# Decoder layer on eight cores: order of work at the recurrence's end and in the tail

## The diff under test

The copies of the states and the outputs' steps come ahead of the weight unit's split in the order of each engine. ScalarE's table load for the square root moves from behind the last gate's evacuation to behind the block's last split. Three instead of two of the tail's high parts are split in the recurrence's block. GpSimd's two low parts (units 1 and 8) go to VectorE. The splits beside the first eight transposed tiles are spread. Norm 0 does two low parts meanwhile instead of one. Norm 0 runs 4 warm-up matmuls instead of 11. The second residual's 8 matmuls move from before the first `out` unit to before the last two.

```diff
--- before.py
+++ after.py
@@ -332,7 +332,7 @@
-WARM_START, WARM_NORM = 19, 11
+WARM_START, WARM_NORM = 19, (4, 11)
@@ -1700,7 +1700,7 @@
 LENT_SCAN, LENT_LEVELS = 1, 3
 LENT_SLOTS = LENT_SCAN + LENT_LEVELS
-EARLY_TAIL = 2
+EARLY_TAIL = 3
 TILES_BEFORE = BEFORE // P
 AFTER_KEYS, AFTER_DIAGONAL = 1, 5
@@ -1755,10 +1755,10 @@
             order.append(("unit", unit))
             pieces.append(p)
             order.append(("whole", p))
+            if after is not None:
+                after(n)
             split(unit)
             unit += 1
-            if after is not None:
-                after(n)
     def values(block):
@@ -1977,10 +1977,6 @@
                         act.activation(V(p.index, t - 1), src, ACT.Copy, scale=tile_valid[:, t - 1:t]).then_inc(main_free, 1)
                 elif p.kind == "gate":
                     act.activation(K.gates[:, p.index * HALF:(p.index + 1) * HALF], src, ACT.Sigmoid).then_inc(main_free, 1)
-                    if p.index == GATE_BLOCKS + LATE_GATES - 1:
-
-                        act.wait_ge(pool_ready, 1)
-                        act.activation(rms[:, 0:1], eps[:, :], ACT.Sqrt)
             for n in range(EARLY, SLOTS):
                 split(n)
@@ -1989,6 +1985,9 @@
             for what, x in ORDER:
                 if what == "split":
                     split(x)
+                    if x == HGRN_UNITS - 1:
+                        act.wait_ge(pool_ready, 1)
+                        act.activation(rms[:, 0:1], eps[:, :], ACT.Sqrt)
                 elif what == "unit":
                     if x == 2:
                         act.activation(prods[:, :], K.hg[:, :], ACT.Sigmoid).then_inc(hg_sig, 1)
@@ -2045,7 +2044,6 @@
                     if h:
                         pool.wait_ge(turn_done, turn_at["keys", h - 1, 1] + 1)
                     pool.tensor_tensor(k_dec[:, :], decay[:, 0:BEFORE], decay[:, 1:BEFORE + 1], ALU.subtract).then_inc(k_made, 1)
-            tail_split_lo(pool, K, 1, W.hi[:, 1, :], W.lo[:, 1, :])
         @block.vector
         def _(dve):
@@ -2153,7 +2151,8 @@
             for h in range(HEADS):
                 dve.scalar_tensor_tensor(K.hgrn_out[:, head_cols(h)], ps[OUT[h % 2]][:, h // 2 * P:(h // 2 + 1) * P],
                                          inv_rms[:, h:h + 1], K.hg[:, head_cols(h)], ALU.mult, ALU.mult).then_inc(normed, 1)
-            tail_split_lo(dve, K, 0, W.hi[:, 0, :], W.lo[:, 0, :])
+            for u in range(2):
+                tail_split_lo(dve, K, u, W.hi[:, u, :], W.lo[:, u, :])
         @block.tensor
         def _(pe):
@@ -2307,21 +2306,13 @@
-GPSIMD_LO = (1, 8)
-
-
-def tail_split_lo(eng, K, u, hi, lo):
-    eng.wait_ge(K.tail_hi_ready, u + 1)
-    done = K.tail_lo_gpsimd if u in GPSIMD_LO else K.tail_lo_ready
-    eng.tensor_tensor(lo, tail_raw(K, u), hi.bitcast(F32), ALU.subtract).then_inc(done, 1)
+def tail_split_lo(dve, K, u, hi, lo):
+    dve.wait_ge(K.tail_hi_ready, u + 1)
+    dve.tensor_tensor(lo, tail_raw(K, u), hi.bitcast(F32), ALU.subtract).then_inc(K.tail_lo_ready, 1)
 def tail_wait_split(eng, K, u):
-
-    if u in GPSIMD_LO:
-        eng.wait_ge(K.tail_lo_gpsimd, GPSIMD_LO.index(u) + 1)
-    else:
-        eng.wait_ge(K.tail_lo_ready, u + 1 - len([x for x in GPSIMD_LO if x < u]))
+    eng.wait_ge(K.tail_lo_ready, u + 1)
 def tail_load(sp, K, u):
@@ -2488,14 +2479,10 @@
                     act.wait_ge(T_ready, k - 1)
                 act.activation(T_hi[:, k, :], ps[HG_TURN[k % 2]][:, k // 2 * P:(k // 2 + 1) * P], ACT.Identity,
                                scale=K.norm_g[:, k:k + 1]).then_inc(T_high, 1)
-                if k == KT // 2 - 1:
-                    split(EARLY_TAIL)
-                    split(EARLY_TAIL + 1)
-                if k == KT - 3:
-                    split(EARLY_TAIL + 2)
-            split(EARLY_TAIL + 3)
+                if k in (1, 3, 5):
+                    split(EARLY_TAIL + k // 2)
             act.activation(pT_hi[:, :, :], pT[:, :, :], ACT.Copy).then_inc(pT_high, 1)
-            for u in range(EARLY_TAIL + 4, SPLIT_SLOTS):
+            for u in range(EARLY_TAIL + 3, SPLIT_SLOTS):
                 split(u)
             for u in range(SPLIT_SLOTS, 2 * SPLIT_SLOTS - 2):
                 split(u)
@@ -2542,20 +2529,15 @@
         @block.gpsimd
         def _(pool):
-            def split(u):
-                tail_split_lo(pool, K, u, w_hi[u % SPLIT_SLOTS], w_lo[u % SPLIT_SLOTS])
-
             pool.wait_ge(pT_high, 1)
             pool.tensor_tensor(pT_lo[:, :, :], pT[:, :, :], pT_hi[:, :, :].bitcast(F32), ALU.subtract).then_inc(pT_ready, 1)
             for n, scale in enumerate((ALPHA, 2 * ALPHA)):
                 pool.tensor_scalar(eye[:, n, :], ident[:, :], scale, None, ALU.mult).then_inc(eye_ready, 1)
-            for u in GPSIMD_LO[1:]:
-                split(u)
         @block.vector
         def _(dve):
             def split(u):
-                if u < TAIL_UNITS and u not in GPSIMD_LO:
+                if u < TAIL_UNITS:
                     tail_split_lo(dve, K, u, w_hi[u % SPLIT_SLOTS], w_lo[u % SPLIT_SLOTS])
             def norm(n, banks, meanwhile):
@@ -2592,10 +2574,9 @@
                 dve.wait_ge(T_high, k + 1)
                 dve.scalar_tensor_tensor(T_lo[:, k, :], ps[HG_TURN[k % 2]][:, k // 2 * P:(k // 2 + 1) * P], K.norm_g[:, k:k + 1],
                                          T_hi[:, k, :].bitcast(F32), ALU.mult, ALU.subtract).then_inc(T_ready, 1)
-                if k == KT // 2 - 1:
-                    split(EARLY_TAIL)
-                    split(EARLY_TAIL + 1)
-            for u in range(EARLY_TAIL + 2, SPLIT_SLOTS):
+                if k % 2:
+                    split(2 + k // 2)
+            for u in range(2 + KT // 2, SPLIT_SLOTS):
                 split(u)
             for h in range(2):
@@ -2615,8 +2596,8 @@
                     split(MERGE_SPLITS)
             for u in range(MERGE_SPLITS + 1, NORM_SPLITS):
                 split(u)
-            norm(0, MIX, [NORM_SPLITS])
-            for u in range(NORM_SPLITS + 1, FIRST_SPLITS):
+            norm(0, MIX, [NORM_SPLITS, NORM_SPLITS + 1])
+            for u in range(NORM_SPLITS + 2, FIRST_SPLITS):
                 split(u)
             for what, x in mixer_splits():
                 if what == "split":
@@ -2687,16 +2668,16 @@
                     ins = pe.transpose(ps[bank][:, n * P:(n + 1) * P], src[:, (first + n) * P:(first + n + 1) * P], ident[:, :])
                 ins.then_inc(done, 1)
-            def residual(n, own, banks):
+            def residual(n, own, banks, opens):
                 pe.wait_ge(eye_ready, n + 1)
                 for k in range(KT):
-                    pe.matmul(ps[banks[k // 4]][:, k % 4 * P:(k % 4 + 1) * P], own(k), eye[:, n, :], start=(k % 4 == 0), stop=False)
+                    pe.matmul(ps[banks[k // 4]][:, k % 4 * P:(k % 4 + 1) * P], own(k), eye[:, n, :], start=opens and k % 4 == 0, stop=False)
             def turn_norm(n):
-                for _ in range(WARM_NORM):
+                for _ in range(WARM_NORM[n]):
                     pe.matmul(ps[NORMED[n][0]][:, :], T_hi[:, 0, :], T_hi[:, four(0), :], start=True, stop=True)
                 for x in range(4):
                     pe.wait_ge(xn_ready[x // 2], 2 * n + x % 2 + 1)
@@ -2713,7 +2694,7 @@
             embed_unit(0)
             pe.wait_ge(merged, 2)
             turn(MERGED[1], m, 4, 4, turned)
-            residual(0, lambda k: K.own_h[:, k * OWN:(k + 1) * OWN], MIX)
+            residual(0, lambda k: K.own_h[:, k * OWN:(k + 1) * OWN], MIX, True)
             by_unit("mix", rows_of, MIX, range(KT - 2), KT, M_PARTS, 4)
             by_half("mix", MIX, KT - 2, M_PARTS, 4)
             embed_unit(1)
@@ -2732,11 +2713,9 @@
                         ins = part(ORDER[u], rows_of(2 * x + z), IN[s % 2], z, (x, z) == (0, 0), (x, z) == (KT // 2 - 1, 1), lo_ready)
                     ins.then_inc(unit_used, 1)
                 else:
-                    if (s, x) == (0, 0):
-                        residual(1, lambda k: y[:, k, :], OUT)
                     pe.wait_ge(gT_ready, s + 1)
                     for h in range(2):
-                        ins = part(ORDER[u], (gT_hi[:, s % 2, x, :], gT_lo[:, s % 2, x, :]), OUT[h], h, False, False)
+                        ins = part(ORDER[u], (gT_hi[:, s % 2, x, :], gT_lo[:, s % 2, x, :]), OUT[h], h, (s, x) == (0, 0), False)
                     ins.then_inc(unit_used, 1)
             for what, x in mixer_steps():
@@ -2754,6 +2733,7 @@
                     ins.then_inc(g_turned, 1)
             s = FFN_STEPS - 1
+            residual(1, lambda k: y[:, k, :], OUT, False)
             pe.wait_ge(gT_ready, s + 1)
             for h in range(2):
                 for f in range(2):
@@ -2791,7 +2771,7 @@
         K.level_masks_dram, K.tile_valid_dram = drams["level_masks"], drams["tile_valid"]
         K.lb_logits_dram, K.norm_g_dram = drams["lb_logits"], drams["norm_g"]
```

(2 more changed lines are left out.)

## The computation

```python
h = LN_1(alpha*h + 0.5*SwiGLU_1(h))
h = LN_2(alpha*h + Mix(h))          # dilated-window attention and the HGRN2 recurrence,
                                    # each projected, gated, merged, one output projection
h = LN_3(alpha*h + 0.5*SwiGLU_2(h))
h = h + sigmoid(h W_pg) * (p W_pp)

# HGRN2: S_t = diag(f_t) S_{t-1} + k_t^T v_t, o_t = q_t S_t; RMS norm of each head, times silu(gate)
# shapes: D_MODEL 1024, D_FF 2816, 8 heads of 128, f32 throughout
```

## The kernel as it stood

| what | before |
|---|---|
| time, median of 3 | 1357.01 us (1354.71 to 1357.95) |
| the profiled execution's own time | 1353.49 us |
| its span, slowest core (core 2) | 1351.2 us |
| spans of the 8 cores | 1344.8 to 1351.2 us |
| TensorE busy | 1328.1 us, 98% |
| VectorE busy | 713.2 us, 53% |
| ScalarE busy | 582.3 us, 43% |
| GpSimd busy | 374.1 us, 28% |
| share of TensorE in the chain that ended last | 90% |
| share of VectorE in that chain | 4% |

### One profiled run, no edit

How to read it: one execution, slowest core, us unless ns; L and a number is a source line. 1 busy time by engine, 2 the same in 40 slices (tenths; PEclk the granted TensorE clock), 3 DMA queues, 4 the chain that set the end, 5 groups by cost and what they waited for, 6 DMA issues and landing times.

```text
span 1351.2 us, 17294 instructions; the slowest of 8 cores (1344.8 to 1351.2 us)
## 1 busy us (share of the span) xinstructions
PE 1328.1 (98%) x6618; PEld 1106.5 (82%) x6618; DVE 713.2 (53%) x948; ACT 582.3 (43%) x879; POOL 374.1 (28%) x279
## 2 busy tenths in 40 slices
PE   8999999999999999999999999999999999989997
PEld 7888888888888778888887988988888888867886
DVE  5745444544454255568675324324543442288996
ACT  5433333333334233367775324223532121376885
POOL 0555556555654033001005423222132000020000
PEclk9999999999999999999999999999999999999999
DMA  7231232222223884476954213113511012399990
GB/s 231 65 111 64 77 94 94 61 81 94 94 73 99 250 272 141 159 239 210 295 180 154 79 48 110 63 48 113 180 40 39 32 59 82 143 309 327 335 343 38
DMA packets 65440, 186.59 MB, mean 138 GB/s; under 512 B 8016, under 2 KB 18128, under 8 KB 65232
## 3 DMA queue, kind: packets, MB, share of 16 engines
q1 hardware_dynamic: 65216, 181.31, 41.0%
q10 hardware_dynamic: 144, 4.19, 1.0%
HBM read 173.42 MB, written 12.06 MB: 137 GB/s over the span
## 4 chain that ended last, share of the span: by engine, by line
PE 90%; DVE 4%; DMA 3%; ACT 1%; issue 1%; POOL 0%; SPq 0%; ACTq 0%; DVEq 0%
PE bank L1246 23%; PE bank L161 18%; PE bank L162 18%; PE bank L163 17%; PE bank L2654 2%; PE bank L2658 2%; PE bank L2655 2%; DMA ffn_lo_raw<-g_rows 2%; DVE hT_lo L2316 1%; PE bank L2227 1%; PE bank L2240 1%; DVE w_lo L2316 1%; PE bank L2201 1%; DMA ffn_x<-in_xT 1%; PE bank L1649 1%; PE bank L253 1%
## 5 line engine op out<-in xcount | busy, mean ns | idle before, releaser
L144 DVE TENSOR_TENSOR w_lo<-w_raw,w_hi 128x1024 fp32r<-128x1024 f32 x104 | 132.0, 1275 | 156.3 <-ACT w_hi L1184 124.8
L161 PE MATMUL bank<-w_hi,hT_hi 128*128 128x512 f32 x480 | 189.8, 395 | 2.9 <-DVE hT_lo L934 2.9
L163 PE MATMUL bank<-w_hi,hT_lo 128*128 128x512 f32 x480 | 187.1, 390 | 0.0
L162 PE MATMUL bank<-w_lo,hT_hi 128*128 128x512 f32 x480 | 186.9, 389 | 0.0
L1246 PE MATMUL bank<-hT_hi,w_hi 128*128 128x512 f32 (+2 forms) x448 | 160.3, 358 | 0.0
L1246 PE MATMUL bank<-hT_lo,w_hi 128*128 128x512 f32 (+2 forms) x448 | 158.2, 353 | 0.0
L1246 PE MATMUL bank<-hT_hi,w_lo 128*128 128x512 f32 (+2 forms) x448 | 157.5, 351 | 0.0
L161 PEld LDWEIGHTS bank<-w_hi,hT_hi 128*128 128x128 f32 x480 | 90.2, 188 | 21.5 <-issue 3.7
L163 PEld LDWEIGHTS bank<-w_hi,hT_lo 128*128 128x128 f32 x480 | 90.1, 188 | 19.2
L162 PEld LDWEIGHTS bank<-w_lo,hT_hi 128*128 128x128 f32 x480 | 90.2, 188 | 17.7
L1246 PEld LDWEIGHTS bank<-hT_hi,w_hi 128*128 128x128 f32 x448 | 84.4, 188 | 14.9 <-issue 4.6
(11 more groups left out here) (367 smaller groups left out, 2894.1 us busy)
## 6 DMA issues: line engine op xcount, KB each, us to landing
w_raw<-in_units SPq DMA_DIRECT2D x168, 512.0 KB, 5.1
ffn_out_raw<-in_units SPq DMA_DIRECT2D x50, 512.0 KB, 5.1
acc<-in_units SPq DMA_DIRECT2D x36, 512.0 KB, 14.4
more_raw<-in_units SPq DMA_DIRECT2D x36, 512.0 KB, 13.6
g_rows<-ffn_tiles SPq DMA_DIRECT2D x44, 256.0 KB, 3.9
ffn_lo_raw<-g_rows SPq DMA_DIRECT2D x22, 256.0 KB, 6.6
ffn_lo_raw<-g_rows SPq DMA_DIRECT2D x44, 128.0 KB, 4.2
acc<-in_x ACTq DMA_DIRECT2D x1, 4096.0 KB, 17.6
```

What stands on the lines that cost most here:

```text
L144: dve.tensor_tensor(self.lo[:, ring_slot(u), :], self.raw_place(u)[0], self.hi[:, ring_slot(u), :].bitcast(F32), ALU.subtract).then_inc(se ...
L161: pe.matmul(out, s_hi, m_hi, start=start and x == 0, stop=False, skip_group_check=onto)
L162: pe.matmul(out, s_hi, m_lo, start=False, stop=False, skip_group_check=onto)
L163: last = pe.matmul(out, s_lo, m_hi, start=False, stop=stop and x == n - 1, skip_group_check=onto)
```

## A guess before measuring

TensorE was taken to bound every touched stretch, with VectorE setting the pace of the gain: 1.2 + 1.2 + 1.8 = 4.2 us, less 0.85 for the residual, is 3.3 us, giving 1353.7 us (range 1350.8 to 1356.6).

## Timing with the edit

Change in run time: -0.43%.

| | before | after |
|---|---|---|
| time, median of 5 runs each | 1357.01 us (1354.71 to 1357.95) | 1350.41 us (1349.69 to 1353.90) |
| ratio | | 0.9957, 95% interval 0.9943 to 0.9972 |
| span of the profiled execution, slowest core | 1351.2 us (core 2) | 1348.0 us (core 0) |
| from the last scan to the end, by core | 294.6 to 294.8 us (5 cores), 296.2 to 296.3 us (3 cores) | 290.0 us (4 cores), 290.3 us (2), 290.8 to 290.9 us (2) |

A forecast was written before the change was run, and what follows sets the result against it.

The forecast's parts named there:

- The order at the recurrence's end: Recurrence's end: copying the last state first removes TensorE's 1.26 us wait; VectorE's next chain starts only some 0.4 us earlier.
- The move off GpSimd: Tail's start: VectorE takes over two low parts (2.4 us) and loses the slowdown beside GpSimd (1.9 us, some more later).
- The norm: First norm: VectorE's 1.28 us idle time fits one more low part, gaining 1.2 us; the shorter warm-up gains nothing.
- The gaps behind the norm: Behind the first norm: VectorE gains the gaps in which it waited for TensorE, 1.8 us.
- The residual: Second residual, 1.78 us: TensorE waits at its old place anyway; at the end it fills 0.93 us, adds 0.85 us.
- The way to slower: After the norm: fewer warm-up matmuls and a still TensorE cost clock, 3.4 us at 1.2 GHz; 1359 us, chance 0.06.
- the sum ahead of the merge: From the recurrence's end to the merge: about 1.2 us is left of the new order and the move off GpSimd.

## Review

### Why the time fell more than predicted

The prediction was a gain of 3.3 us, to 1353.7 us, within 0.3% as the likeliest case; measured were 1350.41 us and a ratio of 0.9957. The median lies 0.4 us below the range that was given, 1350.8 to 1356.6 us; the ratio, taken from the median before, gives 1351.2 us, inside it. The main cause is VectorE: from the RMS norm at the recurrence's end to the third step of the second SwiGLU it set the pace, and the change started this chain earlier and took idle time out of it at two places. From that third step to the last both kernels take 63.4 us. Counted from the last scan of the recurrence to the end, on cores at full clock, the kernel went from 294.7 to 290.0 us. With one part undone at a time:

| part undone | from the last scan to the end | what the part is worth |
|---|---|---|
| recurrence's order and the table load's place | 291.7 us | 1.7 us |
| spread of the splits in the tail's first projection, with the third early high part | 291.7 us | 1.7 us |
| first norm: second low part and short warm-up | 291.4 us | 1.4 us |
| residual's late place | 290.0 us | 0 (0.5 us where the clock fell in the norm) |
| low parts off GpSimd | 289.9 us, one core | -0.1 us |

The parts add up to 4.7 us, the measured difference. The rest up to the ratio's 5.8 us lies within its interval, 3.8 to 7.7 us; falls of the clock to 1.2 GHz go the same way. Where the clock fell in or behind the norm, 3 of 8 cores before and 2 after in the profiled executions, this time went from 296.2 to 290.3 us, 5.9 us.

Point by point:

- **The order at the recurrence's end: right mechanism, too small.** The prediction said that VectorE's next chain would start 0.4 us earlier, as the table load delays the last square. It does delay it (the square starts as the load ends), but the chain starts 1.4 us earlier. The one wait of 1.26 us ahead of the last head's output was counted, and not the earlier heads, where the same order cost 0.4 and 0.3 us (116.5 to 116.1 us from the scan to the first state, 10.1 to 9.7 us from there to the last).
- **The move off GpSimd: wrong.** The prediction gave the gain ahead of the merge to VectorE's low part no longer taking 3.10 us. With the parts back on GpSimd it took 3.07 us again, and on the core whose clock stayed the kernel lost nothing. The Trainium skill, "SBUF — State Buffer", section "SBUF: two separate sides", says that VectorE with two inputs in SBUF and GpSimd hold a shared pair of ports in turn, each for a whole instruction. The trace of this run agrees: GpSimd's instruction of 2.37 us ended at 1189.35 us and VectorE's 1.07 us later, about the length of one part alone, 1.22 us. But the 1.9 us that VectorE lost was paid back by the two parts of 1.15 us that GpSimd did for it; what counts is the sum on VectorE. The price that the prediction left out is another: with the parts on GpSimd TensorE waits 2.1 us for that slow part, and on two of the four cores the clock fell at its end, with 291.1 and 291.5 us against 289.9 us without a fall. The kernel before had no such fall in its profiled execution, so that this doesn't explain the gain.
- **The spread of the splits: missed.** The prediction has no term for it. With the third early high part, from which it was not separated, it is worth 1.7 us: bunched, VectorE and ScalarE waited for each other (0.95 us of VectorE's time), and VectorE's last four parts took 5.35 us in place of 4.93 us, as one of them ran beside an instruction of GpSimd's and took 1.76 us.
- **The norm: right in size, half wrong in cause.** The prediction gave 1.2 us to the second low part and nothing to the shorter warm-up. With both undone 1.4 us came back. At a steady clock it was 0.3 us with the low part alone undone and 0.2 us with the warm-up alone undone: either closes VectorE's idle time of 1.28 us.
- **The gaps behind the norm: too large.** 1.8 us were said for the time in which VectorE waited for TensorE there. From the norm's first output to the third low gated tile the time went from 32.8 to 31.1 us at full clock. 1.15 us of it is the low part that is done earlier, 0.6 us is left for the gaps.
- **The residual: wrong in sum.** The prediction had it cost 0.85 us at the end for nothing. At the end it costs 0.3 us, since the second norm's first statistics had waited for VectorE's low parts anyway, and it gave 0.3 us back in the early steps: with the residual put back there, the third low gated tile came 0.3 us later.
- **The way to slower: not seen.** Falls of the clock with 4 warm-up matmuls did come, on 2 of 8 cores (3 of 8 before, with 11), but they cost 0.3 us, as TensorE waits for VectorE in the steps behind them. With the residual still among these steps a fall cost 0.8 us, with one low part in the norm 1.3 us.

The step that failed most is the sum ahead of the merge: 1.2 us were said, and `mix` starts 3.0 us earlier. The norm and the gaps behind it were put at 3.0 us and are 2.0 us; the residual was put at a loss of 0.85 us, and is one of 0.3 us at the end. So 1.9 us too little stand against 1.0 us too much, and 0.6 us of loss that didn't come: in part the total of 3.3 us came as near to 4.7 us as it did by luck.

### What to carry to other kernels

With one engine at 98% and others at half, look for stretches in which the half-busy engine releases every wait of the busy one; there its idle times are the gain, and work moved on the busy engine can be nearly free, as the residual was here at a steady clock. An instruction slowed by its neighbour counts only if the slowed engine's sum of work grows, or if the wait behind it costs clock. Judge parts of 1 us by a stretch from a mark ahead of the change, since here the time in front of it varied by up to 7.7 us among cores with the same code.

### What the runs showed of the hardware

- Between the last scan and the second norm, on the cores kept, the clock fell with no single wait of TensorE above 2.1 us, and each time from 0.4 us before to 1.5 us behind the end of a wait of 1.3 us or more. In the norm it fell on 5 of 8 cores with one low part and 4 warm-up matmuls, on 3 and 2 of 8 with one low part and 11 (the kernel before, and the changed kernel with its norm), on 2 of 8 with two low parts and 4 (on 2, 2 and 3 of 8 in the experiments with this norm and all eight cores kept), and on none with two and 11. Each of these is one execution, so the counts are rough. It stayed at 1.2 GHz for 3.4 us each time. The price depends on who paces: 1.3 us where TensorE had no slack (290.3 to 291.6 us), 0.3 us where it waited for VectorE. The Trainium skill, "TensorE: Matmul & The Clock Gate", section "HAM oscillation — how this bites in real kernels", tells of the clock falling in waits between bursts of matmuls. These traces agree in kind, with waits that are shorter than those of its example.
- A subtraction on VectorE with both inputs in SBUF took 1.22 us alone, 3.07 us beside one of 2.37 us on GpSimd, and 1.76 us beside one of 0.79 us.
- ScalarE's table load took 1.28 us, and the next activation started 0.01 us behind it (1181.45 to 1182.73 us, then 1182.74 us).
- In the profiled execution of after, loads came late for ScalarE on 7 of 8 cores late in the SwiGLU, at 324 to 336 GB/s on the slowest core, with waits up to 1.6 us; TensorE lost time through it on 2. Before, no such wait was above 0.3 us. In the experiments such waits came up to 1.1 us, and none made the stretch longer by more than 0.1 us. That the shorter tail brings them isn't shown.
